# One transfer of 68 partitions as one of 64 and one of 4: the post-norm weights, the own rows and the result of a hybrid conformer step

**Profiler page.** How to read it: one execution, slowest core, us unless ns; L and a number is a source line. 1 busy time by engine, 2 the same in 40 slices (tenths; PEclk the granted TensorE clock), 3 DMA queues, 4 the chain that set the end, 5 groups by cost and what they waited for, 6 DMA issues and landing times.

```text
span 275.6 us, 3533 instructions; the slowest of 8 cores (272.7 to 275.6 us)
## 1 busy us (share of the span) xinstructions
PE 252.3 (92%) x1255; PEld 166.7 (61%) x1255; DVE 215.4 (78%) x303; ACT 175.9 (64%) x258; POOL 29.8 (11%) x23
## 2 busy tenths in 40 slices
PE   7899999999998999999968999999998978898880
PEld 6899977868575656856535665666654534453440
DVE  0687888999989999996938567999766767786663
ACT  2698966322388999749336449978647566649640
POOL 0000440000058880000000000000000000000000
PEclk9799999999999999999995599999999999999997
DMA  6999999997069999999779999999999999999601
GB/s 138 295 281 317 318 295 311 313 296 149 0 140 287 312 315 320 289 330 226 169 221 271 313 250 289 286 284 267 299 250 301 271 310 319 296 304 318 234 1 40
DMA packets 47865, 70.43 MB, mean 256 GB/s; under 512 B 3220, under 2 KB 26516, under 8 KB 47780
## 3 DMA queue, kind: packets, MB, share of 16 engines
q1 hardware_dynamic: 46568, 66.01, 83.3%
q0 software_dynamic: 1280, 4.20, 4.3%
HBM read 69.38 MB, written 0.82 MB: 255 GB/s over the span
## 4 chain that ended last, share of the span: by engine, by line
PE 48%; DMA 28%; ACT 9%; DVE 8%; issue 4%; SPq 1%; DVEq 0%; ACTq 0%
PE ps L642 19%; DMA w_raw<-w_ffo 11%; PE ps L589 10%; PE ps L522 9%; DVE w_lo L957 7%; DMA w_raw<-w_ffi 7%; DMA w_raw<-w_o 7%; ACT w_hi L767 5%; PE ps L539 2%; DMA xT<-x_t 1%; PE ps L709 1%; PE ps L678 1%; PE ps L699 1%; ACT L758 1%; PE ps L532 1%
## 5 line engine op out<-in xcount | busy, mean ns | idle before, releaser
L957 DVE TENSOR_TENSOR w_lo<-w_raw,w_hi 128x2048 fp32r<-128x2048 f32 (+1 forms) x58 | 130.2, 2251 | 36.1 <-ACT w_hi L767 36.1
L767 ACT CAST w_hi<-w_raw 128x1024 fp32r<-128x1024 f32 (+1 forms) x116 | 113.9, 1035 | 46.7 <-DMA w_raw<-w_ffi 14.8
L1036 DVE SCALAR_TENSOR_TENSOR yc<-uT,params,yc 128x98 f32<-128x98 f32 x120 | 28.2, 307 | 0.0
L642 PE MATMUL ps<-w_lo,hfH 128*68 128x512 f32 x88 | 24.2, 397 | 2.8 <-DVE w_lo L957 2.8
L642 PE MATMUL ps<-w_hi,hfH 128*68 128x512 f32 x88 | 24.8, 399 | 0.7 <-ACT w_hi L767 0.6
L642 PE MATMUL ps<-w_hi,hfL 128*68 128x512 f32 x88 | 23.8, 393 | 0.0
L642 PEld LDWEIGHTS ps<-w_lo,hfH 128*68 128x68 f32 x88 | 11.6, 138 | 13.0 <-DVE w_lo L957 6.1
L1169 POOL DMA_INDIRECT pages<-cache_k,idx x8 | 12.6, 1577 | 59.1 <-DVE idx L1011 29.5
L642 PEld LDWEIGHTS ps<-w_hi,hfL 128*68 128x68 f32 x88 | 12.1, 138 | 8.1
L642 PE MATMUL ps<-w_hi,hoH 128*68 128x512 f32 (+1 forms) x56 | 16.9, 423 | 0.0
L642 PE MATMUL ps<-w_lo,aH 128*68 128x512 f32 x44 | 12.6, 403 | 4.0 <-DVE w_lo L957 3.8
(11 more groups left out here) (177 smaller groups left out, 382.1 us busy)
## 6 DMA issues: line engine op xcount, KB each, us to landing
w_raw<-w_ffi SPq DMA_DIRECT2D x44, 512.0 KB
w_raw<-w_in SPq DMA_DIRECT2D x16, 1024.0 KB
w_raw<-w_ffo SPq DMA_DIRECT2D x10, 1024.0 KB
w_raw<-w_o SPq DMA_DIRECT2D x4, 1024.0 KB
xT<-x_t SPq DMA_DIRECT2D x8, 258.0 KB, 7.5
w_raw<-w_in SPq DMA_DIRECT2D x8, 256.0 KB, 7.7
w_raw<-w_conv SPq DMA_DIRECT2D x2, 1024.0 KB
w_raw<-w_att SPq DMA_DIRECT2D x2, 1024.0 KB
```

Source lines behind the costliest of these rows:

```text
L642: last = pe.matmul(ps[0:n, b, :], rows_[:, k0 + kk, r0:r0 + n], w[:, u % SPL, kk], start=(first and q == 0 and kk == 0), stop=(done and q ...
L767: act.copy(w_hi[:, u % SPL, k0:k1], w_raw[:, u % RAW, k0:k1]).then_inc(s.hi_done, 1)
L957: dve.tensor_tensor(w_lo[:, u % SPL, 0:nk], w_raw[:, u % RAW, 0:nk], w_hi[:, u % SPL, 0:nk], ALU.subtract).then_inc(s.lo_done, 1)
L1036: tap = dve.scalar_tensor_tensor(out=yc[:, k], in0=uT[:, k, w:w + NY], scalar=dw(k, w), in1=yc[:, k], op0=ALU.mult, op1=ALU.add)
```

**Old kernel.**

| what | value |
|---|---|
| median of 3 runs | 274.39 us (274.15 to 275.32) |
| span of the profiled execution, slowest core (5) | 275.6 us |
| spans of the 8 cores in it | 272.7 to 275.6 us |
| busy: PE, DVE, ACT | 92%, 78%, 64% of the span |
| moved by DMA | 70.43 MB, mean 256 GB/s |

**Reference program.**

```python
h = rms(x, g_pre_mix)
[glu | q | k | v | gate_conv | gate_att] = h @ w_in
conv = swish(layer_norm(causal_depthwise_conv(glu))) @ w_conv
att  = stick_breaking_attention(q, k, v, paged cache) @ w_att
m = sigmoid(gate_conv) * conv + sigmoid(gate_att) * att
x = x + rms(m @ w_o, g_post_mix)
x = x + rms((silu(a) * b) @ w_ffn_out, g_post_ffn)   # [a | b] = rms(x, g_pre_ffn) @ w_ffn_in
```

**Modification.**

`PARTS` holds the two ranges of rows, 0 to 64 and 64 to 68. Each of the four transfers becomes two, issued one behind the other by SP, and the waits count the double number.

```diff
+PARTS = ((0, TQ), (TQ, OWN))
...
-                    sp.dma_start(gpost[:], g_post).then_inc(s.ld_gpost, 16)
-                    sp.dma_start(xo[:], x_own).then_inc(s.ld_own, 16)
+                    for r0, r1 in PARTS:
+                        sp.dma_start(gpost[r0:r1], g_post[r0:r1]).then_inc(s.ld_gpost, 16)
+                    for r0, r1 in PARTS:
+                        sp.dma_start(xo[r0:r1], x_own[r0:r1]).then_inc(s.ld_own, 16)
             for c in range(2):
                 sp.wait_ge(s.y_ready, c + 1)
-                sp.dma_start(y_out[:, UC * c:UC * c + UC], yy[:, c]).then_inc(s.stored, 16)
-            sp.wait_ge(s.stored, 16 * 6)
+                for r0, r1 in PARTS:
+                    sp.dma_start(y_out[r0:r1, UC * c:UC * c + UC], yy[r0:r1, c]).then_inc(s.stored, 16)
+            sp.wait_ge(s.stored, 16 * 8)
...
-                    pe.wait_ge(s.ld_own, 16)
+                    pe.wait_ge(s.ld_own, 32)
...
-                    dve.wait_ge(s.ld_gpost, 16)
+                    dve.wait_ge(s.ld_gpost, 32)
...
-                    dve.wait_ge(s.ld_own, 16)
+                    dve.wait_ge(s.ld_own, 32)
```

**Estimate beforehand.** The prediction took the weight stream to bound the kernel, with a hole at about 124 to 138 us. Loads 5.0 plus stores 1.0 gave 6.0 us off 274.4, so 268.4 us, range 266.0 to 272.3.

**Effect.** Faster: a run takes 2.9% less time than it did.

The changed kernel takes 266.84 us (median of five runs, four of them between 265.69 and 268.05), the kernel before 274.39 beside it. The fifth run took 282.11 us, with two cores at 278 and 280 us and a granted clock of 0.89, and all ratios here are those of the fast runs alone. The ratio is 0.9707, with a 95% interval of 0.967 to 0.9744: 8.0 us less (7.0 to 9.1), where 6.0 were forecast. Measured a second time (E11) the ratio was 0.9748 (0.9703 to 0.9793), 6.9 us (5.7 to 8.2). Of the changed kernel's profiled execution time and span are both known, 265.69 and 263.9 us: a span leaves out some 1.8 us. The execution behind the earlier trace rows, with its span of 275.6, was therefore some 3 us above its kernel's median, so the two spans differ by more (11.7 us) than the medians do. The stages are compared one by one for that reason.

A forecast was written before the change was run, and what follows sets the result against it.

The forecast's parts named there:

- The mechanism: `gpost`, `xo` and stores: 68 partitions run on 4 of 16 engines; a quarter of each later weight unit queues behind.
- the signs named for it: No share of 0.25 to 0.30, third `w_o` unit cast at about 136, clock 1.00, SP not stuck, over 5 MB moved.
- The loads' term: 124 to 144 us: `gpost` and `xo` at 212 GB/s, `w_o` at 316, `ffi` at 282; lead 1.51 MB, 5.0 us.
- The dip at 160 to 165: Rate of 244 instead of 282 GB/s, where PE came late; might close too, for 0.19 MB, 0.6 us.
- The stores: End of the kernel: four issues in a row on SP, 1.0 us gained, with 0.2 and 1.2 kept as bounds.
- The base: Profiled span of 275.6 us, taken as 0.4% above the median of 274.4; only the difference was carried over.
- PE's regained time: PE gets back 2.35 and 0.83 us of waiting and at most 6.9 us of low clock; not counted as gain.
- The slow stretch belongs to the `w_o` units: Rival: 212 GB/s stay until the `w_o` units are through; 1.9 + 1.0 us off, 271.5 us; chance 0.18.
- The slow rate goes altogether: Rival: the slow rate and the dip at 160 vanish; 6.8 + 1.2 us off, 266.4 us; chance 0.10.
- The loads' lead doesn't reach the end: Rival: ACT, DVE or PE take over from the stream; 1.0 us off, 273.4 us; chance 0.04.
- The split spreads nothing: Rival: 64 partitions also run on few engines, or parts follow each other on the same ones; 274.4 us; chance 0.03.
- `gpost` freezes every engine: Rival: the whole `gpost` goes at 35 GB/s on all 16 engines, all lists behind it; 281.7 us; chance 0.03.

The follow-up runs named there:

- E11: The changed kernel itself, measured once more beside E9; ratio 0.9748 to the kernel before, 268.97 us.
- E3: Changed kernel with all four transfers cut into two parts of 34 partitions each; ratio 1.0271 to the kernel before, 283.32 us.
- E12: Kernel before, nothing cut, with `gpost` and `xo` padded to 80 rows and the stores as before; ratio 0.978 to the kernel before.
- E1: Changed kernel with the loads still in two parts but the stores whole again; ratio 0.9765 to the kernel before, 269.08 us.
- E2: Changed kernel with the stores still in two parts but the loads whole again; ratio 0.9959 to the kernel before.
- E4: Changed kernel with only `gpost` in two parts, `xo` and the stores whole again; ratio 0.9875 to the kernel before.
- E5: Changed kernel plus 0.79 MB of `w_ffn_out` loaded once more during `ffi` into a tile nothing reads; ratio 0.9792 to the kernel before, 269.25 us.
- E7: Changed kernel with the loads of `gpost` and `xo` issued two units later, behind the last of `w_o`; ratio 0.9696 to the kernel before.
- E6: Changed kernel with `gpost` and `xo` loaded in pieces of 2048 bytes into padded rows; ratio 0.9693 to the kernel before, 266.83 us.
- E9: Changed kernel with the 64 rows of `gpost` and `xo` loaded as 128 half rows on 128 partitions; ratio 0.9718 to the kernel before, 268.18 us.

**Why the prediction came out as it did.**

- **The mechanism.** A transfer of 68 partitions on four engines, whose lists hold up a quarter of each later unit: E3 (two engines, 0.13), E12 (80 rows, full share) and E1 show that the number of engines decides. That each engine works its list in order is read from the waits, and no run shows it by itself. The sign and the place were right, and so were the signs named for it: the 0.28 and 0.26 are gone, the third unit was cast from 136.50 without a wait for DMA where about 136 was foretold, the clock is 1.00, SP isn't stuck, 6.13 MB were moved where I asked for more than 5.
- **The loads' term was too small**: 5.0 us forecast, 6.5 (5.4 to 7.6) measured by E1. The step that failed is the choice of rates. The 3.9 us at 212 GB/s for `gpost` and `xo` came true (core 3: 4 us at 210). But `w_o` then ran at 342 GB/s from 128 to 134 where I took 316, and `ffi` at 317 where I took its later 282. Over ten microseconds that last difference alone is 0.35 MB; 0.43 MB were missing. The miss is close to the noise: in E11 the forecast of 6.0 for the whole lies inside the interval of 5.7 to 8.2.
- **The dip at 160 to 165**, kept for the range's low end: over the eight cores its rate went from 258 to 289 GB/s. But E11, the change again, has 263 there, and E2, with the hole still in it, 274. That the change closes this dip is not shown, and I can't count it as a gain of its own.
- **The stores**: 1.0 forecast, 1.2 in the profiles and 1.1 in E2. The row that fitted was that of the values' stores: 0.53 us for an issue, where 0.55 and 0.49 with gaps had given 0.8 us. The rest is the missing gaps and the last bytes, over some 1.4 us behind the start of the last issue instead of 1.5.
- **The base.** I set the profiled span 0.4% above the median; with the 1.8 us that a span leaves out, that execution was some 1% above it. As only the difference was carried over, this moved nothing.
- **PE's regained time** was called no gain of its own. E4, where PE had all its time back and about half of E1's gain came, and E5, where added bytes cost their full time, bear that out. The 0.57 from which I took its 6.9 us was core 5's alone; the other cores had 0.84 to 0.99.
- **The rivals.** "The slow stretch belongs to the `w_o` units" is out: E7 runs them at 305 GB/s ahead of the loads, and the low rate goes with the loads. "The slow rate goes altogether" gave 266.4, nearest to the measured 266.84, but its mechanism didn't happen: the rate stayed low while the loads were under way, and was made up for behind them. "The loads' lead doesn't reach the end" is out by E1 and E5. "The split spreads nothing" is true of 34 + 34 alone. "`gpost` freezes every engine" didn't come: the lowest microsecond from 120 to 136 on any core of the changed kernel's profile is at 135 GB/s, and the low rate over several is about 200.
- **The rule on disjoint partitions.** The Trainium skill, DMA: Bandwidth & Descriptors, section "Rules for kernel authors", counsels against two transfers to disjoint partitions, as both halves use all 16 engines. Here the measurement decides otherwise: the whole transfer used 4, and the cut is worth 0.9707. Where the premise holds, as for the 80 rows of E12, whole transfers did as much as the cut ones of E1.

**What to carry to other kernels.**

Look for a share of the DMA engines that stands at a simple fraction (0.26, 0.13) while the stream should be full, and count the partitions of what is in flight: 68 went on four engines, 34 on two, 64 on all; 80 left no such fraction. The cost of such a transfer isn't its own time but that of everything queued behind it on the few engines; size it by the bytes that the stretch fails to move, divided by the rate of the stage that sets the end. Padding to a number that divides well did as much here as cutting, with one issue instead of two.

**What the hardware showed that I had not expected.**

- **A low rate with all engines busy.** Loads that fill 64 of 128 partitions ran at some 200 to 220 GB/s at a share of 0.97 to 1.00, whatever the length of their pieces (E6) and wherever they stood (E7); the store of 64 rows ran at 226 and 0.96 with nothing beside it. From 124 to 128, over the eight cores, the change had 221 and 199 GB/s in its two profiles, the 80 rows of E12 240 and the 128 half rows of E9 273. So more partitions raised the rate, but some cores of E9 still had 220 for two microseconds. The Trainium skill, SBUF — State Buffer, section "Door 1: The DMA port swizzle (why `[64,N]` ≈ `[32,N]`)", says that partitions 0 to 63 reach 8 of 16 ports and puts their limit at about 218 GB/s. The rates agree; that it is the ports, no run here shows.
- **What that leaves open.** In the kernel before and in E4, all 16 engines were at 212 to 220 GB/s although only four of them carried the narrow transfer; in E3, with two engines, the others soon ran dry. Why the other twelve slow down isn't settled.
- **The rate behind it.** 342 to 381 GB/s follow the dip (core 3: 381 from 130 to 132), above the 278 to 317 of the stretches further on; E9, whose dip is smaller, stays at 310 over its eight cores. Why the stream makes up for it is open too; loading `gpost` before this stage would show more and wasn't tried.
